# A hybrid SSD and gated-linear-attention decoder layer: where VectorE builds the segment sums' input in the prompt scan

## The chip, the core and the metric

The kernel runs on one core of a Trainium2 chip. The metric is the device time of one execution in microseconds. A core has TensorE (PE, matmuls), VectorE (DVE), ScalarE (ACT), GpSimd (POOL) and SyncE (SP); each works through its own list of instructions in order, and they meet at semaphores. DMA queues move data between the core's memory and HBM. PSUM, the matmuls' output memory, has eight banks, called bank 0 to 7 in the code.

## What is computed

One layer of a decoder for a prompt of 1024 tokens and 8 single new tokens, D_MODEL 1024: a modulated RMSNorm and one input projection; then side by side a Mamba-2 scan (SSD, 16 heads of 64 channels, state 128) and a gated linear attention (GLA, 4 heads); an output projection with gated residual; a second modulated RMSNorm; a retrieval of 16 experts of one neuron for each of 8 heads, each token gathering 128 rows of two tables; and a last RMSNorm. The change lies in the SSD part of the prompt. Per chunk of 128 tokens:

```
cum = jnp.cumsum(dtq * Ar, axis=1)
seg = cum[:, :, None] - cum[:, None, :]
decay = jnp.exp(jnp.where(causal, seg, -jnp.inf))
cb = jnp.einsum('btgn,bsgn->btsg', Cq, Bq)
xdt = xq * dtq[..., None]
y_intra = jnp.einsum('btsg,btsgr,bsgrp->btgrp', cb, decay, xdt)
y_inter = jnp.einsum('btgn,bgrpn->btgrp', Cq, h) * jnp.exp(cum)[..., None]
to_end = jnp.exp(cum[:, -1:] - cum)
h_new = h * jnp.exp(cum[:, -1])[..., None, None] + jnp.einsum('bsgn,bsgr,bsgrp->bgrpn', Bq, to_end, xdt)
```

The segment sums seg are made on TensorE. VectorE writes dta (dt times A, one column for each head) times the triangular mask tri into dec, 128 x 16 heads x 128, and a matmul with the constant matrix later sums it, so that PSUM holds seg for all pairs of tokens.

## The kernel before

The kernel is a chain of phases with a barrier of all engines between them: modulation, norm_in, projections, mix_sample, mix_prompt (the scan of the prompt with the output projection) and experts. The change lies in mix_prompt, which takes about 925 to 1370 us of the span. Its eight tiles of 128 tokens run in order, since each takes the states S and GS of the one before. Each engine has a function tile(n, stage) of its own. Tiles 0, 1 and 2 are written out; on TensorE, ScalarE and VectorE a loop runs tiles 3 to 7. No scheduler orders the work: it stands as the code is written, and the semaphores named below join the engines.

In tile n TensorE does this: transposes of x and B and the products of B and C (L977, L981, L983), behind gs_ready (VectorE's state GS of the tile before) and catT_kept (ScalarE's copy of the turned rows); the segment sums, four matmuls of 512 columns (L993, eight passes in the profile) behind seg_in, the second half of them also behind xs_kept; a part of the output projection of tile n - 1 (L827, out.product, cut into four parts with the help of before(a, b)); the SSD products (L1001, L1005, L1009), whose end y_ps tells; a second part of L827; the attention scores (L1016, L1018) and a transpose (L1023); a third part; the attention's outputs and state (L1031, L1032, L1036) behind att_ready; the last part; and out.turn (L813), the transposes of the rows cat, behind cat_ready.

ScalarE copies xs and b_rows out of PSUM (L1055, L1056, then xs_kept), takes the exponential of the segment sums into dec (L1059) and of the attention's factors, computes the norms' factors ry (L1076) and ro (L1087), and copies the turned rows into catT (L838).

VectorE writes dec (L1110, seg_in), scales x (L1113, behind xs_kept), multiplies dec with cb (L1130), forms the attention's factors (L1133 to L1139) and the second norm of tile n - 2 (L868, L871), adds up y and updates S behind y_ps (L1146 to L1158), masks the attention's scores (L1161, L1163, att_ready), writes cat (L1167 behind ry_ready; L1173 behind ro_ready; L1176, cat_ready), updates GS (L1179, gs_ready) and does the gated residual of tile n - 1 (L858, L860, x1_ready).

SP loads xbc, qk, cum, zgv and x one tile ahead; POOL stores x1 and h2 of finished tiles. After the scan comes the expert phase, 2.8 ms of gathering rows by indirect DMA.

Of the kernel before, what the change touches and what calls it, by code (L numbers as in the profile page):

```python
# [29 lines left out]
NT = SEQ // P  # L30
# [21 lines left out]
def bcast(ap, shape):  # L52
    return ap.to_broadcast(shape)
# [51 lines left out]
class Prog:  # L105
# [30 lines left out]
    def sem(self, name):  # L136
        handle = self.nc.alloc_semaphore(name=name)
        self.sems.append(handle)
        return handle
# [743 lines left out]
def mix_prompt(g):  # L883
# [5 lines left out]
    with ExitStack() as st:  # L889
# [24 lines left out]
        vch, ach, s_out = sem("vch"), sem("ach"), sem("s_out")  # L914
        VSTEPS, ASTEPS = 6, 4
# [184 lines left out]
        def _(dve):  # L1100
# [3 lines left out]
            dve.wait_ge(s_ready, 1)  # L1104
            dve.wait_ge(gs_ready, 1)

            def tile(n, stage):
                ch = Chain(dve, vch, n * VSTEPS)
                dta = g.dta[:, bass.ds(n, 1), :].squeeze(1)
                V.tensor_tensor(dec[:], bcast(dta.unsqueeze(2), [P, HS, P]), bcast(g.tri[:].unsqueeze(1), [P, HS, P]),  # L1110
                                ALU.mult).then_inc(seg_in, 1)
                dve.wait_ge(xs_kept, n + 1)
                V.tensor_tensor(xdt[:], xs[:], per_head(g.dt, n), ALU.mult)  # L1113
                V.tensor_tensor(cb[:], g.bank(4, cols=2 * P, at=2 * P).rearrange("p (c t) -> p c t", c=2),
# [29 lines left out]
                if stage == 0:  # L1144
# [17 lines left out]
                                        bcast(g.blk[:].unsqueeze(1), [P, GH, P]), ALU.mult))  # L1162
                V.tensor_copy(att[0:HALF, :, HALF:P], g.bank(3, rows=HALF, cols=GH * HALF).rearrange(  # L1163
                    "p (h t) -> p h t", h=GH)).then_inc(att_ready, 1)
                dve.wait_ge(ry_ready, n + 1)
                for c in range(2):
                    ins = stt(out=out.cat[:, c * 512:(c + 1) * 512], in0=yb[:, c * R:(c + 1) * R, :].rearrange(  # L1167
# [17 lines left out]
                if stage:  # L1185
                    out.residual(dve, n - 1, stage == 1)

            for n in range(3):
                tile(n, n)
                if n == 0:  # L1190
                    out.prepare(dve)
            with dve.Fori(3, NT) as n:
                tile(n, 3)
            out.modulate(dve, NT - 2, False)
            out.residual(dve, NT - 1, False)
            out.modulate(dve, NT - 1, False)
# [250 lines left out]
class Router:  # L1447
# [4 lines left out]
    VSTEPS = 52  # L1452
# [698 lines left out]
```

## Time and profile before

| | |
|---|---|
| median of 3 runs | 4213.61 us (4212.12 to 4216.41) |
| the profiled execution | 4213.38 us, its span 4211.9 us |
| TensorE busy over the span | 2381.6 us (57%) |
| VectorE busy | 2333.3 us (55%) |
| ScalarE busy | 450.8 us (11%) |
| GpSimd busy | 2133.2 us (51%) |
| software DMA queue, share of 16 engines | 66.3% |
| mean granted TensorE clock | 0.741 of full speed |

The shares are means over phases with different limits: in the expert phase the DMA engines are busy nearly all the time, in the projections and in the scan TensorE is. What a change in the scan is worth is read from the scan's own rows. Times in the rows are microseconds from the span's start.

### The profile page before, as it was taken

The numbers are of one execution on the slowest core, as the hardware profiler recorded it, in microseconds if no ns is written. First come the engines' busy times: TensorE is split into PE (matmuls) and PEld (weight loads), VectorE is DVE, ScalarE is ACT, GpSimd is POOL, SyncE is SP. The second block draws the span as 40 slices with busy tenths as digits, with TensorE's granted clock in tenths as the row PEclk, the third lists the DMA queues.
The fourth block names the chain that finished last, engine by engine and source line by source line (L and its number), as shares of the span: only waits on it lengthen the run. The fifth ranks groups of instructions, "written<-read, shape, count | busy, mean of one in ns | idle before, by whom it ended". The sixth has DMA issues, their size and how long they took to land.

```text
span 4211.9 us, 37125 instructions
## 1 busy us (share of the span) xinstructions
PE 2381.6 (57%) x11649; PEld 1288.7 (31%) x11649; DVE 2333.3 (55%) x4730; ACT 450.8 (11%) x736; POOL 2133.2 (51%) x2281
## 2 busy tenths in 40 slices
PE   8698998368999510543553453453363363363345
PEld 1598776125554510210220220130130030031011
DVE  0562110746664599477477568468568557656610
ACT  1110111213443000000000000000000000000010
POOL 0020110400000254777777777777777777776766
PEclk9799999579999755776765675676575576676567
DMA  7233210444221577999999999999999999999998
GB/s 282 64 99 125 83 63 31 168 186 144 91 90 60 215 278 271 417 414 409 415 410 412 414 418 404 414 412 413 412 419 411 405 420 413 403 419 412 408 363 359
DMA packets 359163, 1268.33 MB, mean 301 GB/s; under 512 B 42387, under 2 KB 67611, under 8 KB 354764
## 3 DMA queue, kind: packets, MB, share of 16 engines
q0 software_dynamic: 308112, 1114.74, 66.3%
q1 hardware_dynamic: 50902, 152.03, 10.3%
q8 instruction: 41, 0.67, 0.1%
q14 instruction: 108, 0.88, 0.1%
HBM read 1218.26 MB, written 48.36 MB: 301 GB/s over the span
## 4 chain that ended last, share of the span: by engine, by line
DMA 20%; POOL 16%; issue 14%; DVE 11%; PE 4%; POOLq 0%; ACT 0%; DVEq 0%; SPq 0%; ACTq 0%
DMA e_down<-in_down,e_idx 13%; POOL e_up L1774 8%; POOL e_down L1774 8%; DMA e_up<-in_up,e_idxT 6%; DVE e_down L2004 6%; PE ps L1877 3%; DVE r_iu L1556 1%; DVE r_work L1561 1%; DVE r_row L1597 1%; DVE r_work L1596 1%; DVE r_v L1552 1%; PE ps L1508 1%; DVE r_pos L1556 1%; DVE r_work L1593 1%; DMA e_down<-in_up,e_idxT 0%
## 5 line engine op out<-in xcount | busy, mean ns | idle before, releaser
L2004 DVE SCALAR_TENSOR_TENSOR e_down<-e_down,ps 128x1024 f32<-128x1024 f32 x1024 | 1232.0, 1220 | 793.1 <-DMA e_down<-in_down,e_idx 775.8
L1877 PE MATMUL ps<-e_up,e_cols 128*32 128x512 f32 x3840 | 812.2, 989 | 1301.7 <-DMA e_up<-in_up,e_idxT 1242.0
L1774 POOL DMA_INDIRECT e_down<-in_down,e_idx x1024 | 984.0, 961 | 400.3 <-issue 263.4
L1774 POOL DMA_INDIRECT e_up<-in_up,e_idxT x960 | 922.9, 961 | 329.0 <-issue 259.9
L1877 PEld LDWEIGHTS ps<-e_up,e_cols 128*32 128x32 f32 x3840 | 158.7, 151 | 1825.2 <-issue 1823.7
L1508 PEld LDWEIGHTS ps<-r_h2T,r_wq 128*128 128x128 f32 x2304 | 287.5, 207 | 85.9 <-issue 84.4
L1508 PE MATMUL ps<-r_h2T,r_wq 128*128 128x128 f32 x2304 | 298.7, 293 | 4.5 <-DMA r_wq<-in_w_query 3.4
L827 PE MATMUL ps<-xo_w_out,xo_catT 128*128 128x512 f32 x512 | 224.6, 592 | 1.7 <-DVE xo_x L860 1.7
L878 POOL DMA_DIRECT2D x_d<-xo_x x8 | 4.3, 542 | 411.4 <-DVE xo_x L860 411.4
L74 PE MATMUL ps<-p_wth,hT_high 128*128 128x512 f32 (+1 forms) x432 | 170.8, 395 | 10.9 <-PEq L410 10.9
L581 POOL DMA_DIRECT2D proj_d<-p_ev x54 | 31.6, 585 | 281.1 <-ACT p_ev L616 281.1
L76 PE MATMUL ps<-p_wth,hT_low 128*128 128x512 f32 (+1 forms) x432 | 171.1, 396 | 0.0
L75 PE MATMUL ps<-p_wtl,hT_high 128*128 128x512 f32 (+1 forms) x432 | 170.5, 395 | 0.0
L74 PE MATMUL ps<-hT_high,p_wh 128*128 128x344 f32 x480 | 155.0, 323 | 8.7 <-DVE p_wl L69 8.7
L76 PE MATMUL ps<-hT_high,p_wl 128*128 128x344 f32 x480 | 154.4, 322 | 0.0
L75 PE MATMUL ps<-hT_low,p_wh 128*128 128x344 f32 x480 | 154.3, 321 | 0.0
L827 PEld LDWEIGHTS ps<-xo_w_out,xo_catT 128*128 128x128 f32 x512 | 96.7, 190 | 117.6 <-issue 117.2
L64 DVE CAST p_wth<-p_wt 128x4096 fp32r<-128x4096 f32 x6 | 13.8, 2292 | 199.3 <-PE ps L76 191.8
L1860 PE MATMUL ps<-ident,r_num 128*128 128x128 f32 x8 | 3.5, 438 | 172.2 <-DVE r_idx L1608 172.2
L1544 ACT ACTIVATE r_e<-r_e 128x64 f32<-128x64 f32 x18 | 4.6, 256 | 879.1 <-DVE r_e L1611 879.1
L74 PEld LDWEIGHTS ps<-hT_high,p_wh 128*128 128x128 f32 x480 | 91.1, 190 | 8.8 <-DVE p_wl L69 8.8
L255 PE MATMUL ps<-w_mod_sb,cT 128*9 128x512 f32 x192 | 85.3, 601 | 14.9 <-DMA w_mod_sb<-in_w_mod 8.1
(359 smaller groups left out, 3096.3 us busy)
## 6 DMA issues: line engine op xcount, KB each, us to landing
w_mod_sb<-in_w_mod SPq DMA_DIRECT2D x12, 2048.0 KB, 8.5
e_down<-in_down,e_idx POOLq DMA_INDIRECT x1024, 7.2
e_up<-in_up,e_idxT POOLq DMA_INDIRECT x960, 7.2
p_wt<-in_w_rows SPq DMA_DIRECT2D x6, 2048.0 KB
proj_d<-p_ev POOLq DMA_DIRECT2D x48, 256.0 KB, 2.3
x_zgv<-proj_d SPq DMA_DIRECT2D x8, 1536.0 KB, 6.3
p_w<-in_w_chan SPq DMA_DIRECT2D x20, 512.0 KB, 4.5
r_wq<-in_w_query SPq DMA_DIRECT2D x4, 2048.0 KB, 20.3
```

The costliest lines, as they stand in the source:

```text
L74: nc.tensor.matmul(out, lhsT[0], rhs[0], start=start, stop=False)
L75: nc.tensor.matmul(out, lhsT[0], rhs[1], start=False, stop=False)
L76: return nc.tensor.matmul(out, lhsT[1], rhs[0], start=False, stop=stop)
L255: last = nc.tensor.matmul(g.bank(2 + b, rows=NS + 1), cT[:, k, :], w[:, b, k, :], start=(k == 0), stop=(k == KD - 1))
L827: last = g.nc.tensor.matmul(g.bank(cols, rows=rs), self.catT[:, k, 0:rs], self.w[:, k, cols * 512:(cols + 1) * 512], start=(k == 0), stop= ...
L1508: last = nc.tensor.matmul(g.bank(4 + b, cols=P, at=m * P), self.wq[:, b, k, m * P:(m + 1) * P], self.h2T[:, k, :], start=(k == 0), stop=(k ...
L1552: last = V.max(vals[:, u, first:first + 8], src(u))
L1556: last = V.max_index(idxs[:, u, first:first + 8], vals[:, u, first:first + 8], src(u))
L1561: last = V.match_replace(src(u), vals[:, u, 0:8], src(u), LOWEST)
L1774: pool.indirect_dma_start(out=out, out_offset=None, in_=io[table], in_offset=bass.IndirectOffsetOnAxis(ap=numbers, axis=0)).then_inc(lande ...
L1877: last = mm(g.ps[j * WIN:(j + 1) * WIN, half * 512:(half + 1) * 512], cols[:, at:at + WIN], row[:, half * 512:(half + 1) * 512], start=(q ...
L2004: V.scalar_tensor_tensor(out=down[s][:], in0=down[s][:], scalar=1.0, in1=row, op0=ALU.mult, op1=ALU.mult, accum_out=out).then_inc(sem, 1)
```

## The change

VectorE's first instruction of a tile, which writes dec, becomes a function segments(n) of its own. It is issued for tile 0 ahead of the tiles, and for tile n + 1 within tile n, between the masks of the attention's scores and the wait for ry_ready. Since the last tile has no tile after it, VectorE's loop runs tiles 3 to 6, and tile 7 is written out behind it. The other engines' code stays as it is.

```
-            def tile(n, stage):
-                ch = Chain(dve, vch, n * VSTEPS)
+            def segments(n):
                 dta = g.dta[:, bass.ds(n, 1), :].squeeze(1)
                 V.tensor_tensor(dec[:], bcast(dta.unsqueeze(2), [P, HS, P]), bcast(g.tri[:].unsqueeze(1), [P, HS, P]),
                                 ALU.mult).then_inc(seg_in, 1)
+
+            def tile(n, stage, more=True):
+                ch = Chain(dve, vch, n * VSTEPS)
                 dve.wait_ge(xs_kept, n + 1)
...
                 V.tensor_copy(att[0:HALF, :, HALF:P], g.bank(3, rows=HALF, cols=GH * HALF).rearrange(
                     "p (h t) -> p h t", h=GH)).then_inc(att_ready, 1)
+                if more:
+                    segments(n + 1)
                 dve.wait_ge(ry_ready, n + 1)
...
+            segments(0)
             for n in range(3):
                 tile(n, n)
                 if n == 0:
                     out.prepare(dve)
-            with dve.Fori(3, NT) as n:
+            with dve.Fori(3, NT - 1) as n:
                 tile(n, 3)
+            tile(NT - 1, 3, False)
             out.modulate(dve, NT - 2, False)
```

On VectorE, at the end of the attention's masks in the loop's body, there stands before (ps is PSUM; ISA and REGISTER_ALU rows are waits and address arithmetic):

```order
L1161 TENSOR_TENSOR x_att<-ps,blk 128x512
L89 REGISTER_ALU
L1163 COPY x_att<-ps 64x4x64
L1167 SCALAR_TENSOR_TENSOR xo_cat<-x_yb,x_ry,x_ssdn 128x512 x2
L1173 SCALAR_TENSOR_TENSOR xo_cat<-ps,x_ro,x_glan 128x256 x4
```

and with the change, at the same place of VectorE's list (the line numbers have moved by 2 to 4):

```order
L1163 TENSOR_TENSOR x_att<-ps,blk 128x512
L89 REGISTER_ALU
L1165 COPY x_att<-ps 64x4x64
L1109 ISA
L1109 TENSOR_TENSOR x_dec<-dta,tri 128x2048
L1171 SCALAR_TENSOR_TENSOR xo_cat<-x_yb,x_ry,x_ssdn 128x512 x2
L1177 SCALAR_TENSOR_TENSOR xo_cat<-ps,x_ro,x_glan 128x256 x4
```

The segment input has moved in between the masks and the first write of cat. At the loop's head, behind the residual (L858, L860) of the tile before, VectorE has before:

```order
L858 TENSOR_TENSOR xo_x<-ps,xo_gate 128x1024
L860 TENSOR_TENSOR xo_x<-xo_x 128x1024
L1192 UNCONDITIONAL_BRANCH
L1192 ISA
L1110 TENSOR_TENSOR x_dec<-dta,tri 128x2048
L1112 REGISTER_ALU
L1113 REGISTER_ALU
L1113 TENSOR_TENSOR x_xdt<-x_xs,dt 128x1024
```

and with the change:

```order
L858 TENSOR_TENSOR xo_x<-ps,xo_gate 128x1024
L860 TENSOR_TENSOR xo_x<-xo_x 128x1024
L1197 UNCONDITIONAL_BRANCH
L1197 ISA
L1115 ISA
L1115 TENSOR_TENSOR x_xdt<-x_xs,dt 128x1024
```

Nothing stands any more between the residual of tile n - 1 and the first use of xs.

## Rows read from the trace of the kernel before

**Rows 1.** Busy time by window: one tile's length, and the head of tile 4.

```profile
core 0: us, PE busy (x) PEld busy (x) DVE busy (x) ACT busy (x) POOL busy (x), PEclk, DMA share, GB/s
1181.00:1232.00 51.00, 48.91 (x187) 28.48 (x188) 32.39 (x41) 21.64 (x38) 1.06 (x2) 1.00 0.31 93
1130.00:1135.00 5.00, 4.11 (x6) 1.89 (x7) 4.88 (x8) 0.92 (x3) 0.00 (x0) 0.66 0.67 211
```

**Rows 2.** All waits of TensorE, 976 to 1384 us: total, times, longest.

```profile
PE ps L1490 <- DMA r_h<-h_d: 18.9, 1, 18.9
PE ps L993 <- DVE x_dec L1110: 10.2, 6, 1.7
PE ps L981 <- ACT xo_catT L838: 2.1, 6, 0.3
PE ps L827 <- DVE xo_x L860: 1.7, 1, 1.7
```

**Rows 3.** Timeline of TensorE, tile 6: start, length, instruction, idle before.

```profile
1232.48 0.39 PE L983 MATMUL ps<-x_xbc 128*128 128x128 f32 x2
1234.61 3.70 PE L993 MATMUL ps<-x_dec,later 128*128 128x512 f32 x8 [1.75 <-DVE x_dec L1110]
...
1281.64 1.04 PE L977 MATMUL ps<-ident,x_xbc 128*128 128x128 f32 x8
```

**Rows 4.** Timeline of VectorE and ScalarE at the head of tile 6.

```profile
1231.13 1.22 DVE L860 TENSOR_TENSOR xo_x<-xo_x 128x1024 f32<-128x1024 f32 x1
1232.27 2.28 DVE L1110 TENSOR_TENSOR x_dec<-dta,tri 128x2048 f32<-128x2048 f32 x1
1234.47 1.22 DVE L1113 TENSOR_TENSOR x_xdt<-x_xs,dt 128x1024 f32<-128x1024 f32 x1
...
1233.82 0.38 ACT L1056 ACTIVATE x_b_rows<-ps 128x256 f32<-128x256 f32 x1
```

**Rows 5.** Timeline of TensorE, tile 1 to the head of tile 2.

```profile
977.98 0.39 PE L983 MATMUL ps<-x_xbc 128*128 128x128 f32 x2
978.20 3.60 PE L993 MATMUL ps<-x_dec,later 128*128 128x512 f32 x8
981.64 8.75 PE L827 MATMUL ps<-xo_w_out,xo_catT 128*128 128x512 f32 x20
...
1025.13 1.04 PE L977 MATMUL ps<-ident,x_xbc 128*128 128x128 f32 x8
```

**Rows 6.** Timeline of TensorE, tile 2 to the head of tile 3.

```profile
1027.01 0.39 PE L983 MATMUL ps<-x_xbc 128*128 128x128 f32 x2
1028.98 3.70 PE L993 MATMUL ps<-x_dec,later 128*128 128x512 f32 x8 [1.58 <-DVE x_dec L1110]
...
1076.00 1.04 PE L977 MATMUL ps<-ident,x_xbc 128*128 128x128 f32 x8
```

**Rows 7.** Timeline of VectorE behind the masks, tile 5 and (last row) tile 0.

```profile
1211.99 0.42 DVE L1163 COPY x_att<-ps 64x256 f32<-64x256 f32 x1
1213.28 1.41 DVE L1167 SCALAR_TENSOR_TENSOR xo_cat<-x_yb,x_ry,x_ssdn 128x512 f32<-128x512 f32 x2 [0.88 <-ACT x_ry L1076]
1225.18 1.66 DVE L1173 SCALAR_TENSOR_TENSOR xo_cat<-ps,x_ro,x_glan 128x256 f32<-128x256 f32 x4 [10.49 <-ACT x_ro L1087]
...
961.22 1.41 DVE L1167 SCALAR_TENSOR_TENSOR xo_cat<-x_yb,x_ry,x_ssdn 128x512 f32<-128x512 f32 x2 [2.34 <-ACT x_ry L1076]
```

**Rows 8.** Timeline of ScalarE and the weight loads, tile 1.

```profile
979.32 0.38 ACT L1056 ACTIVATE x_b_rows<-ps 128x256 f32<-128x256 f32 x1
979.75 0.36 PEld L993 LDWEIGHTS ps<-x_dec,later 128*128 128x128 f32 x2 [0.50 <-ACT x_b_rows L1056]
```

**Rows 9.** Timeline of VectorE at the arrival of y_ps, tile 5.

```profile
1201.25 1.23 DVE L1146 TENSOR_TENSOR x_yt<-x_xs,x_dskip 128x1024 f32<-128x1024 f32 x1 [3.46 <-PE ps L1005]
```

**Rows 10.** Timeline of TensorE, tile 4.

```profile
1130.89 5.34 PE L993 MATMUL ps<-x_dec,later 128*128 128x512 f32 x8 [1.75 <-DVE x_dec L1110]
```

**Rows 11.** Timeline of VectorE, the scan's first instruction.

```profile
923.79 0.91 DVE L1102 MEMSET x_S<- 128x1024 f32 x1 [3.44 <-PEq L146]
```

More of the change, by code:

```diff
@@ L1105, in _, with segments @@
             dve.wait_ge(gs_ready, 1)
-            def tile(n, stage):
-                ch = Chain(dve, vch, n * VSTEPS)
+            def segments(n):
                 dta = g.dta[:, bass.ds(n, 1), :].squeeze(1)
@@ L1111, in tile @@
                                 ALU.mult).then_inc(seg_in, 1)
+            def tile(n, stage, more=True):
+                ch = Chain(dve, vch, n * VSTEPS)
                 dve.wait_ge(xs_kept, n + 1)
@@ L1164, in tile @@
                     "p (h t) -> p h t", h=GH)).then_inc(att_ready, 1)
+                if more:
+                    segments(n + 1)
                 dve.wait_ge(ry_ready, n + 1)
@@ L1186, in tile @@
                     out.residual(dve, n - 1, stage == 1)
+            segments(0)
             for n in range(3):
@@ L1191, in _ @@
                     out.prepare(dve)
-            with dve.Fori(3, NT) as n:
+            with dve.Fori(3, NT - 1) as n:
                 tile(n, 3)
+            tile(NT - 1, 3, False)
             out.modulate(dve, NT - 2, False)
```

## The prediction

> **What bounds the kernel now.** I read the change first, to know which stage to look at: it touches only VectorE's part of the prompt scan, eight tiles between about 925 and 1380 us of the span. Then the windows by stage. In a stretch of 51 us, one tile long, TensorE is busy for 48.91 us at a granted clock of 1.00, while VectorE is busy for 32.39 us and ScalarE for 21.64 [rows 1]. So TensorE sets the pace of the scan, and the question is where it still waits. The list of its waits gives it whole: from tile 1 to the start of the expert phase there are four entries [rows 2]. One is the expert phase's own load (18.9 us). The largest of the others is L993, the segment-sum matmuls, which waited for VectorE's L1110 six times, 10.2 us in all. The other two stay as they are: 2.1 us for the copy of catT and 1.7 us once at the end.
>
> Next the timeline at the head of a tile, here tile 6. TensorE starts its last pair L983 at 1232.48 and L993 only at 1234.61 [rows 3]. On VectorE the order is residual L860 at 1231.13, L1110 from 1232.27 for 2.28 us, then L1113 at 1234.47 [rows 4]. L993 starts 0.06 us after L1110 ended (1234.55). So in this tile what ends the wait last is L1110, and it is late because VectorE reaches it only after the states and the residual of the tile before.
>
> Tile 1 shows the same code without that wait. It has no residual ahead of it, so L1110 was done early. There L993 starts at 978.20, 0.22 us after the last pair L983 at 977.98, which is simply the pitch of the matmuls [rows 5].
>
> **The change part by part.**
>
> *The wait that goes.* With L1110 done some 20 us earlier, L993 of tiles 2 to 7 should follow L983 as in tile 1. The idle figures understate what this is worth, since the modelled end of a matmul overlaps the next start, and since the first weight load then hides too. So I compare start to start, from L983 to L977 of the next tile. Tile 6: 1281.64 - 1232.48 = 49.16 us [rows 3]. Tile 1: 1025.13 - 977.98 = 47.15 us [rows 5]. The difference is 2.01 us. Tile 2: 1076.00 - 1027.01 = 48.99 us [rows 6], a difference of 1.84 us; its wait was 1.58 us where the looped tiles show 1.75. Tiles 2 and 3 are written out, tiles 4 to 7 come behind a backward branch of VectorE's loop, hence the 0.17 us. Sum: 2 x 1.84 + 4 x 2.01 = 11.7 us.
>
> *The instruction's new place.* L1110 now stands between L1163 and L1167 and takes 2.28 us there. In tile 5 the masks' copy L1163 starts at 1211.99 and lasts 0.42 us, and the next work that someone waits for is L1173 at 1225.18, before which VectorE stood idle for 10.49 us, waiting for ScalarE's ro [rows 7]. L1167 in between (1.41 us) writes the SSD half of cat, which TensorE reads only at its turn, together with the half that L1173 writes. L1110 would run from about 1212.4 to 1214.7 and L1167 from there to 1216.1, still 9 us ahead of 1225.18. In tile 0, the tightest, there is an idle of 2.34 us ahead of L1167 itself, against 2.28 us [rows 7]. So the cost is nothing; the cover is the wait for ro. Without that cover it would be 2.28 us in each of seven tiles, 16 us. att_ready is signalled by L1163, ahead of the moved instruction, so TensorE's attention products don't see it. No DMA is issued by the moved instruction, and nothing changes on SP's or POOL's queue; it writes dec when y_ps has said that TensorE is through with it, a wait that stands earlier on VectorE and isn't new.
>
> *What is late next.* Removing the wait brings L993 forward, and its second half needs xs_kept, ScalarE's copies L1055 and L1056. In tile 1 L1056 ends at 979.70, and the weight load for the fifth of the eight matmuls starts at 979.75, released by it [rows 8]; without a wait that matmul is due at 978.20 + 4 x 0.43 = 979.92. The slack is about nothing, but nothing is lost either: L827 comes at 981.64, that is 3.44 us for eight matmuls, 0.43 each [rows 5]. In tile 6 L1056 ends at 1233.82 + 0.38 = 1234.20, 1.72 us after L983's 1232.48 [rows 3, 4], and in tile 1 it is 979.70 - 977.98 = 1.72 too. So the later tiles should run like tile 1, with this as the new edge.
>
> *VectorE behind it.* Its L1113 also needs xs_kept, so it will start at about 1234.23 instead of 1234.47, only 0.24 us earlier, while TensorE comes 2.0 us earlier. What it has to deliver until TensorE's L1005 (masks, products, modulate) keeps a slack: ahead of L1146 VectorE sat idle for 3.46 us [rows 9], of which 3.46 - 2.01 + 0.24 = 1.7 us are left. So no new wait there, and from L1146 on all engines move together with TensorE.
>
> *The clock.* In tile 4 L993 took 5.34 us where it takes 3.70 in its neighbours [rows 6, 10], and the granted clock of 1130 to 1135 us was 0.66: for some of it TensorE ran at 1.2 instead of 2.4 GHz [rows 1]. That cost 1.64 us, once. It came right behind the 1.75 us of idle that the change removes. In tile 1, without such a wait, L993 takes its 3.60 us [rows 5]. I take it that this fall goes too (+1.6 us), and keep 0 as the other end.
> The Trainium skill, TensorE: Matmul & The Clock Gate, on the clock gate, says that the default state is throttled and activity releases the throttle; the trace agrees as far as the only fall in tiles 2 to 7 sits behind a pause. By that rule the 1.6 us would go; without it the sum is 11.7 us.
>
> *The loop.* VectorE's last tile is written out, its loop makes four rounds instead of five. The instructions are the same, minus one branch back. Branches show up to 0.17 us [rows 3, 6, 10], and now lie under the wait for xs_kept. Cost nothing; the upper bound is below.
>
> *The sum.* The profiled execution took 4213.4 us (span 4211.9), and the median of the runs is 4213.6, so they are the same. 4213.4 - 11.7 - 1.6 = 4200.1 us. The expert phase begins behind a barrier that waits for the scan's end, so the gain is passed on whole.
>
> **The rivals.**
> 1. *The wait goes, the clock's fall stays or comes elsewhere.* For it: five of the six waits had no fall behind them [rows 2, 10], so the pause alone doesn't make it. 4213.4 - 11.7 = 4201.7 us.
> 2. *ScalarE's copies take the place of the wait.* Slack about nothing [rows 8]; if xs_kept comes 0.3 to 1 us later relative to L983 than in tile 1, six tiles lose 2 to 6 us: 4202 to 4206, middle 4204 us. Against it: 1.72 us in both tiles that I compared.
> 3. *Code loading on VectorE.* Leaving the loop for code that is written out could stall it. The nearest row is the 3.44 us of idle at the start of the scan's code [rows 11], for which a jump and a barrier are in one sum. Less VectorE's new slack ahead of L1113 (xs_kept at 1234.20, L860 done at 1232.35, so 1.85 us), it would cost 1.6 us: 4201.7 us.
> The Trainium skill, Runtime: NRT & Kernel Launch, on instruction fetch, says that a taken branch whose target lies outside the loaded pages must wait for a fetch. It speaks against loops more than against this change, which takes one backward branch away; no run so far shows a fetch by itself.
> 4. *The change does nothing*, because another semaphore ends the wait at the same time. Against it: tile 1. 4213.4 us.
> 5. *Slower: the clock falls more often.* Place: the long products L827 of tiles 1 to 7, now with hardly a pause. Price: 1.64 us for each fall as in tile 4 [rows 6, 10]. The gain of 11.7 us is used up at seven falls, and 0.2% slower than before needs 11.7 + 8.4 = 20.1 us, twelve falls, two in each tile: with fourteen, 4213.4 - 11.7 + 23.0 = 4224.7 us. Against it: the clock is 1.00 over a tile with 48.91 us of work in 51 [rows 1].
>
> **How the numbers follow.** Forecast 4200.1 us with a chance of 0.52; rival 1 0.20; rival 2 0.12; rival 3 0.05; rival 4 0.08; rival 5 0.03. What a measurement of this kernel can tell from no change is about 0.2%, 8.4 us, so faster means below 4205.2. The runs of before lie between 4212.1 and 4216.4, some 2 us to either side of their middle. The forecast's own range is thus 4198 to 4203. The range reaches down to 4197 (2 us of scatter and 1 for pauses that hide more than tile 1 shows) and up to 4206.5, which takes in rivals 1, 3 and 2. Rivals 4 and 5 and the scatter of the rest stay out, under 2 in 10. Faster 0.85: the forecast, rivals 1 and 3, and two thirds of rival 2. Same 0.11: the rest of rival 2 and rival 4, less 0.01 for its scatter. Slower 0.04: rival 5 and that 0.01.
>
> **What would show it.** In the profile after: no wait of L993 for VectorE; L993 0.2 us behind the last L983 in every tile; heads of tiles (L977) about 49.0 us apart instead of 50.9 and 51.0; VectorE's segment inputs right behind the masks' copy, its wait for ro about 8 us instead of 10.49 and L1173 no later relative to TensorE; a wait of L1113 for ScalarE of about 1.8 us, which is new and costs nothing; granted clock 1.00 throughout tiles 2 to 7. I would be wrong if TensorE waited in the middle of L993 for xs_kept, if L1001 or L1016 waited for VectorE, or if the time after the scan (1380 us to the end) grew.

## The result, and the profile after

| | before | with the change |
|---|---|---|
| first comparison, median | 4212.80 us (6 runs, 4210.13 to 4216.41) | 4195.51 us (6 runs, 4192.93 to 4201.88) |
| ratio, 95% interval | | 0.9961 (0.9948 to 0.9974) |
| the profiled execution | 4213.38 us, span 4211.9 | 4195.50 us, span 4193.9 |

The kernel became faster, by 17.3 us in this comparison. The forecast was a gain of 13.3 us and a time of 4200.1 us; what came lies 4.6 us below that time and 1.5 us below the range, which ended at 4197.0 us. The experiments below ask where the other 4 us are from. Two more comparisons of the same two kernels gave 16.0 and 13.3 us.

The page of the changed kernel begins:

```profile
span 4193.9 us, 37108 instructions
PE 2379.3 (57%) x11649; PEld 1286.4 (31%) x11649; DVE 2332.8 (56%) x4730; ACT 451.7 (11%) x736; POOL 2134.4 (51%) x2281
```

The work is the same to a few us on every engine, and VectorE has the same 4730 instructions. So the time came out of waits. TensorE's waits from 976 to 1384 us, as in [rows 2]:

```profile
PE ps L1496 <- DMA r_h<-h_d: 18.9, 1, 18.9
PE ps L1514 <- DMA r_wq<-in_w_query: 3.3, 1, 3.3
PE ps L981 <- ACT xo_catT L838: 2.1, 6, 0.3
PE ps L827 <- DVE xo_x L860: 1.6, 1, 1.6
```

The entry of 10.2 us for L993 is gone and none has taken its place. (L1514 is the expert phase's, which now begins within the window.) The timeline of TensorE at tile 6 answers to [rows 3]:

```profile
1217.47 0.39 PE L983 MATMUL ps<-x_xbc 128*128 128x128 f32 x2
1217.69 3.60 PE L993 MATMUL ps<-x_dec,later 128*128 128x512 f32 x8
1221.13 8.75 PE L827 MATMUL ps<-xo_w_out,xo_catT 128*128 128x512 f32 x20
...
1264.62 1.04 PE L977 MATMUL ps<-ident,x_xbc 128*128 128x128 f32 x8
```

L993 follows L983 by 0.22 us instead of 2.13, and from L983 to the next L977 it is 47.15 us, exactly tile 1's figure before [rows 5]. VectorE's timeline behind the masks of tile 5 and at the head of tile 6, which answers to [rows 4, 7]:

```profile
1196.98 0.42 DVE L1165 COPY x_att<-ps 64x256 f32<-64x256 f32 x1
1197.33 2.27 DVE L1109 TENSOR_TENSOR x_dec<-dta,tri 128x2048 f32<-128x2048 f32 x1
1199.52 1.40 DVE L1171 SCALAR_TENSOR_TENSOR xo_cat<-x_yb,x_ry,x_ssdn 128x512 f32<-128x512 f32 x2
1210.18 1.66 DVE L1177 SCALAR_TENSOR_TENSOR xo_cat<-ps,x_ro,x_glan 128x256 f32<-128x256 f32 x4 [9.26 <-ACT x_ro L1087]
...
1216.24 1.22 DVE L860 TENSOR_TENSOR xo_x<-xo_x 128x1024 f32<-128x1024 f32 x1
1219.34 1.23 DVE L1115 TENSOR_TENSOR x_xdt<-x_xs,dt 128x1024 f32<-128x1024 f32 x1 [1.88 <-ACT x_b_rows L1056]
```

The moved instruction lies under two waits: the 0.88 us for ry that L1167 had in [rows 7] are gone, and of the 10.49 us for ro 9.26 are left. The new wait of 1.88 us ahead of L1115 is the one that costs nothing: TensorE's next need of xdt is 10 us away. ScalarE and the weight loads there, as in [rows 8], and VectorE at y_ps, as in [rows 9]:

```profile
1218.81 0.38 ACT L1056 ACTIVATE x_b_rows<-ps 128x256 f32<-128x256 f32 x1
1219.24 0.36 PEld L993 LDWEIGHTS ps<-x_dec,later 128*128 128x128 f32 x2 [0.50 <-ACT x_b_rows L1056]
...
1186.25 1.22 DVE L1148 TENSOR_TENSOR x_yt<-x_xs,x_dskip 128x1024 f32<-128x1024 f32 x1 [1.56 <-PE ps L1005]
```

The fifth weight load is released by ScalarE's copy, as in tile 1 before, and the matmul behind it is not late. A tile's length of windows, and the head of tile 4, where the clock had been 0.66 [rows 1]:

```profile
core 0: us, PE busy (x) PEld busy (x) DVE busy (x) ACT busy (x) POOL busy (x), PEclk, DMA share, GB/s
1168.00:1217.00 49.00, 48.66 (x187) 28.41 (x188) 32.41 (x41) 21.74 (x38) 1.06 (x2) 1.00 0.32 96
1117.00:1122.00 5.00, 4.66 (x27) 3.18 (x26) 3.16 (x3) 3.60 (x5) 0.53 (x1) 1.00 0.79 291
```

**Where the 18.0 us of the two spans come from.** I divided both profiled executions at the same instructions of TensorE: the first L977 of the scan, the L977 of tile 1 and of tile 2, the last turn L813, and the expert phase's first transpose.

| stretch | before | after | difference |
|---|---|---|---|
| start to the first L977 | 928.62 | 925.34 | -3.28 |
| tile 0 | 47.51 | 45.21 | -2.30 |
| tile 1 | 49.00 | 48.93 | -0.07 |
| tiles 2 to 7 | 305.80 | 292.42 | -13.38 |
| end of the scan | 50.24 | 50.08 | -0.16 |
| experts | 2830.73 | 2831.92 | +1.19 |

Tiles 2 to 7, the only ones where L993 waited, gave 13.38 us, and the prediction's sum for them was 13.3. The time after the scan, whose growth the prediction named as a sign of being wrong, is 1.2 us longer in this pair; copies of the changed kernel put it at 2826.3 and 2829.0 us, so this is not the change's doing. The rest, 4.6 us net, lies in stretches in which the change takes no wait away. The question for the chip was whether it belongs to the change all the same.

### The profile page after: what moved, and what is told of

Same layout as the page of the kernel before. It is cut to its first block, busy times and chain, and to the rows that moved or that the text cites. A ratio compares the mean times of both kernels' runs of the same rounds, so it can differ in the third digit from the quotient of the medians.

```text
span 4193.9 us, 37108 instructions
## 1 busy us (share of the span) xinstructions
PE 2379.3 (57%) x11649; PEld 1286.4 (31%) x11649; DVE 2332.8 (56%) x4730; ACT 451.7 (11%) x736; POOL 2134.4 (51%) x2281
## 4 chain that ended last, share of the span: by engine, by line
DMA 22%; POOL 15%; issue 14%; DVE 13%; PE 4%; POOLq 0%; ACT 0%; DVEq 0%; SPq 0%; ACTq 0%
DMA e_down<-in_down,e_idx 16%; POOL e_up L1780 8%; POOL e_down L1780 7%; DVE e_down L2010 7%; DMA e_up<-in_up,e_idxT 5%; PE ps L1883 3%; DVE r_iu L1562 1%; DVE r_work L1567 1%; DVE r_pos L1562 1%; DVE r_v L1558 1%; DVE r_row L1603 1%; DVE r_work L1602 1%; DMA e_down<-in_up,e_idxT 1%; PE ps L1514 1%; DVE r_top L1558 1%
## 5 line engine op out<-in xcount | busy, mean ns | idle before, releaser
L1514 PEld LDWEIGHTS ps<-r_h2T,r_wq 128*128 128x128 f32 x2304 | 285.5, 206 | 87.1 <-issue 85.6
L1514 PE MATMUL ps<-r_h2T,r_wq 128*128 128x128 f32 x2304 | 296.7, 291 | 4.4 <-DMA r_wq<-in_w_query 3.3
L827 PE MATMUL ps<-xo_w_out,xo_catT 128*128 128x512 f32 x512 | 224.5, 592 | 1.6 <-DVE xo_x L860 1.6
L827 PEld LDWEIGHTS ps<-xo_w_out,xo_catT 128*128 128x128 f32 x512 | 96.7, 190 | 117.4 <-issue 117.1
L1540 ACT ACTIVATE r_qT<-ps 128x512 f32<-128x512 f32 x36 | 21.5, 597 | 662.7 <-PE ps L1514 662.7
```

Source lines behind the costliest of these rows:

```text
L827: last = g.nc.tensor.matmul(g.bank(cols, rows=rs), self.catT[:, k, 0:rs], self.w[:, k, cols * 512:(cols + 1) * 512], start=(k == 0), stop= ...
L1514: last = nc.tensor.matmul(g.bank(4 + b, cols=P, at=m * P), self.wq[:, b, k, m * P:(m + 1) * P], self.h2T[:, k, :], start=(k == 0), stop=(k ...
```

## The experiments

Two theories: A, the change is worth the 13.4 us of tiles 2 to 7, and the rest is spread of stages that it doesn't touch. B, the change also does something elsewhere, through the code that it writes out (tile 7 on VectorE), which moves all of VectorE's later code, the expert phase's loops among it. Each kernel below was profiled and timed beside the kernel before; experiments 1, 2, 4 and the first run of 3 ran on one chip, 5, 7, 8 and the second run of 3 on another, 6 on a third.

**1. The kernel before, a copy.**

> The kernel before, unchanged, profiled and timed once more. Theory A (what exceeds 13.3 us is scatter of stages that the change doesn't touch): ratio 1.000 within 0.1%; in its profile tiles 2 to 7, from L977 of tile 2 to the last turn L813, take 304.2 us, plus 1.64 for each fall of the clock (305.8 in the first profile); the head of tile 0 and the length of tile 0 (47.5 us in the first profile) differ by some us from the first profile with no change in the code. Theory B (the change itself also shortens tile 0 and the phases ahead): both come out again as 928.6 and 47.5 us, within 0.3.

Measured: 4212.30 us, ratio 1.0008 (0.9999 to 1.0017). Tiles 2 to 7 took 305.81 us, with L993 at 5.34 us in tile 4 once more. The first L977 came at 927.42 instead of 928.62, further off than B allows; tile 0 took 47.51 us again, as B says.

**2. The changed kernel, a copy.**

> The changed kernel, unchanged, profiled and timed once more. Theory A (scatter outside tiles 2 to 7): tiles 2 to 7 again take 292.4 us, and head and length of tile 0 (925.3 and 45.2 us in its first profile) are not the same again; the median lies 11.7 to 15 us under that of before on this chip. Theory B (the change shortens tile 0 and the phases ahead too): 925.3 and 45.2 us again within 0.3, and the median 17 to 18 us under before.

Measured: 4195.16 us against 4211.12 us, ratio 0.9965 (0.9952 to 0.9979). Tiles 2 to 7: 292.41 us. Tile 0 took 47.23 us, not 45.21. So the 2.3 us of tile 0 are not the change's. But the first L977 came at 925.23 us, within 0.3 of the first profile, as B says, and the 16.0 us of median gain lie between what A and B expected. The question stayed open.

**3. The loop's part alone.**

```
-            with dve.Fori(3, NT) as n:
+            with dve.Fori(3, NT - 1) as n:
                 tile(n, 3)
+            tile(NT - 1, 3)
```

> Only the loop's part of the change: VectorE's loop runs tiles 3 to 6 and tile 7 is written out; the segment input stays at the head of its tile. Theory A (only the wait of L993 counts): same as before within 0.1%; L993 of tiles 3 to 7 still waits for VectorE, in tile 7 0.17 us less than behind a branch. Theory B (the code's layout shifts something outside the scan): a part of the 17 us shows here, more than 3 us in the median.

Measured: 4208.52 us, ratio 0.9995 (0.9986 to 1.0004). Tiles 2 to 7: 305.81 us, as before. A copy, run later on another chip:

> The loop's part alone once more: VectorE's loop runs tiles 3 to 6, tile 7 is written out, the segment input stays where it was. Theory A (only the wait of L993 counts, the rest is scatter): ratio to before 1.000, and stages outside tiles 2 to 7 scatter again. Theory B (longer written-out code on VectorE shifts something outside the scan): 2.5 to 4 us faster again, and an expert phase of 2826 to 2828 us.

Measured: 4209.29 us against 4212.44 us, ratio 0.9992 (0.9982 to 1.0001); tiles 2 to 7 took 305.82 us, the expert phase 2826.76 us. The two medians are 2.6 and 3.2 us under before, while both intervals reach 1.000. The second copy met both points that B had staked on it, 2.5 to 4 us and an expert phase of 2826 to 2828 us; the first had 2827.0 us there. One detail of the expectation missed: the wait of L993 in tile 7 was 1.75 us, not 0.17 less. That corrects a step of the prediction (below).

**4. The move alone**, with the loop's five rounds (relative to the changed kernel; the column of dta that the ninth, unread input is made of is cleared first):

```
+            V.memset(g.dta[:, NT, :], 0.0)
             V.memset(S[:], 0.0).then_inc(s_ready, 1)
...
-            with dve.Fori(3, NT - 1) as n:
+            with dve.Fori(3, NT) as n:
                 tile(n, 3)
-            tile(NT - 1, 3, False)
```

> Only the move: the segment input is issued in the tile before, in every tile, and the loop keeps its five rounds; tile 7 builds one input more (of a ninth tile, from a cleared column), which nobody reads. Theory A: as the changed kernel, within 0.1%: tiles 2 to 7 take 292.4 us, since the extra 2.28 us lie under the wait for ro. Theory B: above the changed kernel by what the loop's part gives, more than 3 us.

Measured: 4197.64 us against 4211.12 us, 13.5 us less, ratio 0.9971 (0.9960 to 0.9982). Tiles 2 to 7: 292.41 us. The move alone gives the whole of the scan's gain, so the loop's part is not needed for it. The distance to the changed kernel, 2.5 us, is near what B wanted (more than 3 us).

**5. Empty instructions in place of the written-out tile.**

```
+                if stage == 0:
+                    for _ in range(45):
+                        dve.nop(nofuse=True)
                 dve.wait_ge(xs_kept, n + 1)
```

> The kernel before with 45 empty instructions on VectorE in tile 0 of the scan, ahead of L1113, where VectorE sat idle for 5.07 us waiting for xs_kept; they shift all code behind them as the written-out tile does, and change no order. Theory A: same as before. Theory B (the code's place matters): 2.5 to 4 us faster, as the loop's part alone. If empty instructions take more than 5 us in all, tile 0 gets longer by what is over.

Measured: 4209.01 us against 4212.44 us, ratio 0.9991 (0.9982 to 1.0000). That, too, is what B expects. Its profile had the expert phase at 2830.92 us, though, the same as before, so the trace showed no place where the gain would be. The empty instructions cost nothing visible: from the segment input to the scaling of x it was 7.36 us before and 7.37 us here, with 5.07 us of idle in both.

**6. Copies of four kernels side by side on a third chip**, to separate A from B.

> The kernel before once more, as a measure of how far two copies of one kernel come apart in a call: the first copy came out 0.08% above the runs it was compared with. Theory A (what the changed kernel gained above 13.4 us is such a spread): again up to 0.1% to either side. Theory B (the code's place gives 3 us): within 0.03% of before.

> The kernel before with 45 empty instructions on VectorE in tile 0, once more. Theory A: between 0.999 and 1.001, anywhere. Theory B: 0.9990 to 0.9993 again, and below both copies of before.

> Only the move, with the loop's five rounds, once more. Theory A (the move is worth 13.4 us, the rest is spread): 10 to 17 us under before, on either side of the changed kernel. Theory B: 13.4 us, and 2.5 to 4 us above the changed kernel again.

> The changed kernel a third time. Theory A: 10 to 17 us under before. Theory B: 16 to 17.5 us under before again. In its profile tiles 2 to 7 take 292.4 us by both.

| kernel | median | against 4211.15 us | ratio, interval |
|---|---|---|---|
| before, a third copy | 4211.41 | +0.3 | 0.9999 (0.9990 to 1.0008) |
| padded, again | 4211.16 | 0.0 | 0.9998 (0.9989 to 1.0007) |
| the move alone, again | 4197.69 | -13.5 | 0.9968 (0.9957 to 0.9979) |
| the changed kernel, third | 4197.84 | -13.3 | 0.9972 (0.9960 to 0.9984) |

On this chip B missed two of its points: the padded kernel is not faster, and the changed kernel is not below the move alone. The third copy of before is within the 0.03% that B had staked, and within A's 0.1%. That is not enough to drop B. The interval of the changed kernel reaches from 6.7 to 16.8 us of gain and so takes in the 16 us that B wanted, and on the other two chips the loop's part alone had come out at or near what B says.

The divisions of all fourteen profiles don't settle it either. Tiles 2 to 7 took 305.7 to 305.8 us in all seven kernels with the segment input at its old place, and 292.4 us in the five profiles of the changed kernel and of the move alone: that part is the move's. The other stages scatter by several us. Sorted by the place of the segment input they show nothing: the scan started at 925.4 to 931.2 us with the old place and at 925.2 to 929.6 with a new one, and the expert phase took 2826.8 to 2832.0 and 2826.3 to 2833.2 us. But B is about the written-out tile 7, and sorted by that, after the fact, they do differ:

| | scan's first L977 | expert phase |
|---|---|---|
| tile 7 written out, seven profiles | 925.2 to 929.6, median 925.9 | 2826.3 to 2831.9, median 2827.0 |
| loop of five rounds, seven profiles | 926.7 to 931.2, median 928.6 | 2829.2 to 2833.2, median 2830.9 |

The medians of the runs point the same way (experiments 7 and 8 are counted in). Of the seven kernels with tile 7 written out, five gained 2.6 to 3.9 us more than tiles 2 to 7 explain, experiment 7's 1.4 us more (its longer tiles 0 and 1 allowed for), and only the third copy of the changed kernel nothing. With five rounds, the copies of before and the move alone came out between 1.2 us less and 0.1 us more; the padded kernel gave 3.4 us once and nothing once. So the spread between copies is real, about 1 us for most and over 3 us for the padded kernel, but a gain of 2 to 3 us from the written-out tile is not excluded. These runs leave it open, and no row shows a mechanism for it.

**7. Without the cover.** The segment input one step later, behind the wait for ro:

```
-                if more:
-                    segments(n + 1)
                 dve.wait_ge(ry_ready, n + 1)
...
                               scalar=ro[:, h:h + 1], in1=glan[:], op0=ALU.mult, op1=ALU.mult)
+                if more:
+                    segments(n + 1)
                 ch.step(ins)
```

> The changed kernel with the segment input one step later: behind L1177, the attention half of cat, and ahead of L1180, which makes cat ready; so the wait for ro no longer covers it. The theory of the prediction (it is free only under that wait): cat is ready 2.28 us later, and TensorE, which came to its turn 0.75 us after cat in tile 5, waits 1.6 us in each of tiles 1 to 6 and 2.3 us more in tile 0: the time from head to head is about 50.6 us instead of 49.03, in all 11 to 12 us more than the changed kernel, which leaves 1 to 3 us of gain over before. Rival (any place ahead of the next tile's head does): 49.03 us again and the time of the changed kernel.

Measured: 4208.85 us against 4212.44 us, ratio 0.9988 (0.9979 to 0.9997): of the gain 3.6 us are left. Tiles 2 to 7 took 299.63 us, 7.2 more than with the change, tile 0 and tile 1 49.25 and 50.98, each 2 more than in most profiles. From head to head it is 50.47 us, where 50.6 were expected. Tiles 0 to 7 together lost 11 us against the changed kernel, not the 16 us that the prediction had put at seven times 2.28: in tiles 2 to 6 it is 1.44 us a tile, since cat used to be ready some time ahead of the turn. TensorE's waits from 960 to 1384 us, three of their entries, and the timelines of VectorE and TensorE at the head of tile 6:

```profile
PE ps L813 <- DVE xo_cat L1180: 15.4, 7, 8.1
PE ps L981 <- ACT xo_catT L838: 2.1, 6, 0.4
PE ps L827 <- DVE xo_x L860: 1.6, 1, 1.6
```

```profile
1224.86 1.66 DVE L1175 SCALAR_TENSOR_TENSOR xo_cat<-ps,x_ro,x_glan 128x256 f32<-128x256 f32 x4 [10.48 <-ACT x_ro L1087]
1226.43 2.28 DVE L1109 TENSOR_TENSOR x_dec<-dta,tri 128x2048 f32<-128x2048 f32 x1
1228.63 1.22 DVE L1180 TENSOR_TENSOR xo_cat<-xo_cat,x_zgv 128x1024 f32<-128x1024 f32 x1
...
1229.90 1.97 PE L813 MATMUL ps<-ident,xo_cat 128*128 128x128 f32 x16 [1.22 <-DVE xo_cat L1180]
```

The rival that any place ahead of the next head would do falls. In tile 5 the instruction starts 30.8 us behind the tile's first L977 in the changed kernel and 45.2 us behind it here; the first place is free, the second gives back most of the gain.

**8. The next wait.** The changed kernel, and TensorE waits at L981 for the first half of catT alone:

```
-                    pe.wait_ge(out.catT_kept, n * 2)
+                    pe.wait_ge(out.catT_kept, n * 2 - 1)
                 for c in range(2):
...
                 pe.wait_ge(seg_in, n + 1)
+                if stage:
+                    pe.wait_ge(out.catT_kept, n * 2)
```

> The changed kernel, and TensorE waits at L981 only for the first half of catT (L981 writes bank 4, which that half frees) and for the second half ahead of L993. By the theory that TensorE alone sets the pace and still waits 0.34 us at L981 in tiles 2 to 7: head to head 48.7 us, 2 us less in all. Rival (the slack of xs_kept, about nothing, takes it back): 49.0 us again, with a wait in the middle of L993.

Measured: 4192.58 us against 4212.44 us, ratio 0.9952 (0.9938 to 0.9966), the lowest median here. Tiles 2 to 7: 289.07 us, 3.35 us less than with the change. The timeline of TensorE at tile 6:

```profile
1216.99 1.04 PE L977 MATMUL ps<-ident,x_xbc 128*128 128x128 f32 x8
1217.87 0.27 PE L981 MATMUL ps<-ident,x_xbc 128*128 128x128 f32 x1
...
1218.53 3.60 PE L995 MATMUL ps<-x_dec,later 128*128 128x512 f32 x8
1221.97 8.32 PE L827 MATMUL ps<-xo_w_out,xo_catT 128*128 128x512 f32 x19
```

A wait listed at 0.34 us was worth 0.56 us a tile (49.03 to 48.47), and the block L995 still takes 3.44 us to L827, so xs_kept took nothing back: ScalarE's copies start with xs_ps and moved along. Tiles 2 to 7 explain 16.7 of the 19.9 us of gain; the other 3 us are again a kernel with tile 7 written out.

## Why the prediction was right or wrong

*What bounds the scan, and the wait that goes.* Right. L993's wait is gone in every tile, and the start-to-start reckoning, 2 x 1.84 + 4 x 2.01 us, holds: the tiles are 49.03 us apart. Summing the idle figures of the list would have given 10.2.

*The new place costs nothing under the wait for ro.* Right, and shown by its opposite in experiment 7: there it lies on the path. Two sizes were off. Without cover a tile loses 1.44 us in tiles 2 to 6 and about 2 us in tiles 0 and 1, 11 us in all and not 16, since cat had been ready ahead of the turn. And the idle left is 9.26 us, where I had said about 8: the 0.88 us for ry took a part of the 2.28.

*What is late next.* Right for xs_kept: 1.72 us behind L983 (1217.47 to 1219.19), the matmuls not late. VectorE's slack ahead of L1148 is 1.56 us where 1.7 were forecast.

*The clock's fall.* Right, and better supported than I had it. I gave rival 1 a chance of 0.20, that it would stay or come elsewhere. All seven profiles with the old wait have exactly one such L993, of 5.24 to 5.35 us, in tile 4 (five times), 3 or 5; all seven without the wait have none. Two of them, of the padded kernel and of the third copy of before:

```profile
1079.77 5.30 PE L993 MATMUL ps<-x_dec,later 128*128 128x512 f32 x8 [1.58 <-DVE x_dec L1110]
```

```profile
1183.98 5.24 PE L993 MATMUL ps<-x_dec,later 128*128 128x512 f32 x8 [1.75 <-DVE x_dec L1110]
```

So the 1.6 us belong to the wait and went with it. Why one pause in six is followed by a fall these runs don't show.

*The loop.* That it costs nothing was right; whether it gains something is the open point of experiment 6. The reason given for 0.17 us was wrong. I put it down to the backward branch, and counted tile 3 as written out, though it is the loop's first round. VectorE's rows show otherwise: L1110 starts 1.14 us after L860 in tile 2 (written out), 1.14 us in the loop behind the branch, and 1.15 and 1.14 us where the two runs of experiment 3 leave the loop. The 0.17 lies earlier, between L1179 and L858. In the loop of the kernel before, and of experiment 3 alike, the row ahead of the next tile's head has an idle of its own, which the written-out tiles' lack:

```profile
1024.24 1.22 DVE L858 TENSOR_TENSOR xo_x<-ps,xo_gate 128x1024 f32<-128x1024 f32 x1
...
1229.87 1.23 DVE L858 TENSOR_TENSOR xo_x<-ps,xo_gate 128x1024 f32<-128x1024 f32 x1 [0.20 <-DVE x_GS L1179]
```

The first row closes tile 1, the second tile 5. The loop's body has waits and address arithmetic on registers there, which is the likely cause; no run takes them out. Leaving the loop, rival 3's place, cost nothing.

*The number.* The step that failed is the allowance beside the sum: "The runs of before lie between 4212.1 and 4216.4, some 2 us to either side of their middle", from which came a range that ended at 4197.0, 2 us of scatter and 1 us of hidden pauses below the forecast. The effect in tiles 2 to 7 was within 0.1 us of the sum's 13.3. Of the 4.6 us by which the time came out lower, 0.6 are the baseline (a median of 4212.80 where I took 4213.4) and 4.0 are gain that the sum does not have.

The runs show two things in its place and don't settle how much is whose. First, the spread is larger than three runs said: single executions of the kernel before reached from 4203.8 to 4219.2 us on one chip, copies of before came out at +1.2 (4212.30 against 4211.12) and +0.3 us against before, and the padded kernel at -3.4 and 0.0. Within copies of one kernel the start of the scan moved by 3.8 us (before) and the expert phase by 5.6 us (changed). Second, the prediction put the written-out tile 7 at nothing, and the kernels that have it were mostly 2 to 3 us faster than the scan explains. The changed kernel came out at -17.3, -16.0 and -13.3 us, 15.5 on average, and the move alone at -13.5 twice.

Tile 0 is a part of the first profile's 4.6 us that no edit owns, and that I had not looked at: 45.21 us in two profiles and 47.0 to 47.5 in eleven others (all but experiment 7's). The two first profiles part at the attention's outputs (L1031, L1032), which begin at 955.70 us in the changed kernel and at 958.93 us in the kernel before, 30.4 and 30.3 us behind the first L977. From there to L1036 it is 3.55 and 5.83 us. The windows over this start, the changed kernel's first and then before's:

```profile
955.00:960.00 5.00, 4.61 (x23) 3.88 (x22) 4.22 (x5) 4.05 (x8) 0.00 (x0) 1.00 0.71 231
```

```profile
958.00:963.00 5.00, 5.00 (x14) 3.87 (x15) 2.25 (x4) 3.73 (x6) 0.00 (x0) 0.50 0.75 265
```

In the first TensorE ran these products at full clock (2.4 GHz), in the second most of them at half (1.2 GHz), and that made the 2.3 us. The changed kernel's second and third profiles had the slower form, the move alone had each once.

*The rivals.* ScalarE's copies did not take the wait's place, leaving the loop cost nothing, the change did what it says, and the clock did not fall more often: 1.00 over a tile with 48.66 us of work in 49.

## What to carry to other kernels

Find a place where the same code runs without the wait in question, here tile 1, and take the gain start to start between the two; the listed idle was short for both waits here (1.75 us for 2.01, 0.34 us for 0.56). An instruction that is early enough in its own list costs nothing only under a wait that its engine has anyway: look for that wait on the moving engine first, and then at what the next writer behind it owes. And before a few tenths of a percent are ascribed to anything, time copies of one kernel: the spread between them sets the range, not the runs of one copy. Where an edit has two parts, as here the move and the loop, sort all copies by each part before the rest is called spread.

## What the runs showed of the hardware

A pause of TensorE of under 2 us in an otherwise full stretch (1.75 or 1.58 us listed idle, after 0.34 of another) was followed by half clock (1.2 GHz), once in six such pauses, in every one of seven profiles. It lengthened L993 by 1.6 us; at 0.43 us a pass at full clock that is, by estimate, some four of its eight passes. It never came in the seven profiles without the pause, though one of these had pauses of 1.22 us ahead of L813. Where the clock stands in a stretch with many gaps, as tile 0, changed between executions and made 2.3 us. From L860 to the next instruction VectorE took 1.14 us in written-out code, 1.14 us behind its loop's backward branch, and 1.14 and 1.15 us behind the loop's exit. 45 empty instructions under an idle time of 5 us cost nothing that a row shows.
